# A tail of five token tiles, rearranged into a pipeline with part of its mixing on GpSimd

## What was changed

In one round t, the mixing of tile t + 1, the projection, residual and norm of tile t, the router's matmuls of tile t - 1 and the routing of tile t - 2 now share the engines. The square of the DeltaNet row, the product of bonus and v, and the norm, gain and gate of the DeltaNet half go to GpSimd; the mixed rows are written over `v_tm` and `z_tm`. The projection is issued in two halves, with the next tile's gate between them. The wait for the second load of x (`x_again`) moves from ahead of the loop to the first residual.

```diff
 # TensorE
-            tail_pe(0, True)
-            for t in range(1, NT - 1):
-                tail_pe(t, True)
-            tail_pe(NT - 1, False)
+            oT_pe(0)
+            for t in range(NT):
+                if t + 1 < NT:
+                    yT_pe(t + 1)
+                pe.wait_ge(*s_oT.act.at(f"oT{t}1"))
+                mix_pe(t, 0)
+                if t + 1 < NT:
+                    gate_pe(t + 1)
+                mix_pe(t, 1)
+                if t:
+                    h2T_pe(t - 1)
+                if t + 1 < NT:
+                    oT_pe(t + 1)
+                if t:
+                    logits_pe(t - 1)
+            h2T_pe(NT - 1)
+            logits_pe(NT - 1)
 # GpSimd (new)
+            for t in range(NT):
+                S.begin(t)
+                pool.wait_ge(*s_mix.dve.at("sum", t))
+                yg = y_g[:, t, :]
+                nc.gpsimd.tensor_tensor(tz, yg, yg, ALU.mult).then_inc(*S.tick("gsq"))
+                if t:
+                    pool.wait_ge(*s_mix.dve.at("gn", t - 1))
+                nc.gpsimd.tensor_tensor(by_head(tv, RD), by_head(v_tm[:, t, :], RD), bonus[:, t, :].unsqueeze(2).to_broadcast([P, RH, RD]), ALU.mult).then_inc(*S.tick("vb"))
+                pool.wait_ge(*s_mix.dve.at("rs", t))
+                nc.gpsimd.tensor_tensor(by_head(tz, GD), by_head(yg, GD), t_st[:, 24:28].unsqueeze(2).to_broadcast([P, GH, GD]), ALU.mult).then_inc(*S.tick())
+                pool.wait_ge(*S.so_far())
+                nc.gpsimd.tensor_tensor(by_head(tz, GD), by_head(tz, GD), gng.unsqueeze(1).to_broadcast([P, GH, GD]), ALU.mult).then_inc(*S.tick())
+                pool.wait_ge(*S.so_far())
+                nc.gpsimd.tensor_tensor(z_tm[:, t, :], tz, z_tm[:, t, :], ALU.mult).then_inc(*S.tick("oz"))
 # ScalarE
-            tail_act(0, True)
-            for t in range(1, NT - 1):
-                tail_act(t, True)
-            tail_act(NT - 1, False)
+            for t in range(NT):
+                oT_act(t)
+                if t + 1 < NT:
+                    mix_act(t + 1)
+                if t >= 2:
+                    pick_act(t - 2)
+                square_act(t)
+                root_act(t)
+                if t:
+                    h2T_act(t - 1)
+            pick_act(NT - 2)
+            h2T_act(NT - 1)
+            pick_act(NT - 1)
 # VectorE
-            dve.wait_ge(x_again, 32)
...
-            tail_dve(0, 0)
-            for t in range(1, NT - 1):
-                tail_dve(t, 1)
-            tail_dve(NT - 1, 1, False)
+            for t in range(NT):
+                if t + 1 < NT:
+                    mix_dve(t + 1, 0)
+                if t >= 2:
+                    pick_dve(t - 2)
+                if t == 0:
+                    dve.wait_ge(x_again, 32)
+                x2_dve(t, 0)
+                if t + 1 < NT:
+                    mix_dve(t + 1, 1)
+                x2_dve(t, 1)
+                h2_dve(t)
+            pick_dve(NT - 2)
+            pick_dve(NT - 1)
 # transfers: the first expert's weights, then the second's
-            sp.wait_ge(*s_mix.dve.at("o", NT - 1))
+            sp.wait_ge(*s_mix.dve.at("gn", NT - 1))
+            sp.wait_ge(*s_mix.pool.at("oz", NT - 1))
...
-            sp.wait_ge(*s_tail.pe.at("mix1", NT - 1))
+            sp.wait_ge(*s_oT.pe.at(f"mix{NT - 1}1"))
```

More of the change, by code:

```diff
@@ L207, in program @@
         tl = fm[:, 0:8, :].rearrange("p a b -> p (a b)")
-        o_tm, oT, h2, h2T = tl[:, 0:D], quad(tl[:, D:2 * D], P), tl[:, 2 * D:3 * D], quad(tl[:, 3 * D:4 * D], P)
+        tv, tz, oT, h2, h2T = tl[:, 0:RW], tl[:, RW:D], quad(tl[:, D:2 * D], P), tl[:, 2 * D:3 * D], quad(tl[:, 3 * D:4 * D], P)
         ta, tb = tl[:, 4 * D:4 * D + 512], tl[:, 4 * D + 512:5 * D]
+        x_add = bias_row[:, 0:512]
         cst = fm[:, FM_Q2:FM_Q2 + 4, :].rearrange("p a b -> p (a b)")
@@ L267, in program @@
         gzero, lora_in, rzero, rstate_in, rstate_out = sem("gzero"), sem("lora_in"), sem("rzero"), sem("rstate_in"), sem("rstate_out")
+        s_oT, s_pick = ST("oT", False), ST("pick", True)
         s_mix, s_tail, s_route, s_fin = ST("mix", True), ST("tail", True), ST("route", False), ST("fin", False)
@@ L439, in _ @@
             keep_rows(NT - 2)
-            sp.wait_ge(*s_tail.pe.at("mix1", NT - 1))
+            sp.wait_ge(*s_oT.pe.at(f"mix{NT - 1}1"))
             for i in range(2):
                 sp.dma_start(e_home[1][i], w_dram[i][:, 1, :]).then_inc((ga_in, up_in)[i][1], 16)
+            keep_rows(NT - 1)
             sp.dma_start(bias_row[:, :], A["final_norm_g"].partition_broadcast(P)).then_inc(fin_in, 16)
-            keep_rows(NT - 1)
-            sp.wait_ge(*s_tail.pe.at("logits", NT - 1))
+            sp.wait_ge(*s_oT.pe.at(f"logits{NT - 1}"))
             sp.wait_ge(h2_out, 16 * NT)
@@ L986, in _, with yT_pe @@
             pe.sem_inc(*s_mix.pe.open())
[L988 to L992, removed]
+            def yT_pe(t):
+                s_mix.pe.begin(t)
+                if t:
+                    pe.wait_ge(*s_mix.dve.at("gn", t - 1))
                 for ft in range(FT):
-                    m = nc.tensor.transpose(ps[0][:, P * ft:P * (ft + 1)], y_fm[:, ft, P * it:P * (it + 1)], ident)
+                    m = nc.tensor.transpose(ps[0][:, P * ft:P * (ft + 1)], y_fm[:, ft, P * t:P * (t + 1)], ident)
@@ L995, in mix_pe, with gate_pe @@
                 m.then_inc(*s_mix.pe.tick("yT"))
[L996 to L1002, removed]
-                    for k in range(4):
[L1004 to L1014, removed]
+            def gate_pe(t):
+                pe.wait_ge(*s_mix.dve.at("yc", t))
+                nc.tensor.matmul(ps[0][:, :], fm[:, FM_LORA + 1, P * t:P * (t + 1)], g2w, start=True, stop=True).then_inc(*s_mix.pe.tick("gate"))
@@ new lines, in oT_pe, with mix_pe @@
+            def oT_pe(t):
+                S.begin(t)
+                pe.wait_ge(*s_mix.dve.at("gn", t))
+                pe.wait_ge(*s_mix.pool.at("oz", t))
+                for b, half in enumerate((v_tm, z_tm)):
+                    for k in range(4):
+                        m = nc.tensor.transpose(ps[1 + b][:, P * k:P * (k + 1)], half[:, t, P * k:P * (k + 1)], ident)
+                    m.then_inc(*s_oT.pe.tick(f"oT{t}{b}"))
+            def mix_pe(t, b):
+                if t:
+                    pe.wait_ge(*s_tail.dve.at(f"x2{b}", t - 1))
+                for k in range(KD):
+                    m = nc.tensor.matmul(ps[3 + b][:, :], oT[:, k, :], wout[:, k, 512 * b:512 * (b + 1)], start=k == 0, stop=k == KD - 1)
+                m.then_inc(*s_oT.pe.tick(f"mix{t}{b}"))
@@ L1015, in tail_pe, with h2T_pe @@
+            def h2T_pe(t):
+                pe.wait_ge(*s_tail.dve.at("h2", t))
                 for b in range(2):
@@ L1017, in tail_pe, with logits_pe @@
                         m = nc.tensor.transpose(ps[5 + b][:, P * k:P * (k + 1)], h2[:, P * (4 * b + k):P * (4 * b + k + 1)], ident)
-                    m.then_inc(*S.tick(f"h2T{b}"))
-                pe.wait_ge(*s_tail.act.at("h2T1", it))
+                    m.then_inc(*s_oT.pe.tick(f"h2T{t}{b}"))
+            def logits_pe(t):
+                pe.wait_ge(*s_oT.act.at(f"h2T{t}1"))
+                if t:
+                    pe.wait_ge(*s_pick.dve.at("el", t - 1))
                 for k in range(KD):
                     m = nc.tensor.matmul(ps[7][:, 0:GROUPS + NE], h2T[:, k, :], rw_[:, k, :], start=k == 0, stop=k == KD - 1)
-                m.then_inc(*S.tick("logits"))
-            mix_pe(0)
+                m.then_inc(*s_oT.pe.tick(f"logits{t}"))
+            yT_pe(0)
+            gate_pe(0)
             pe.wait_ge(wout_in, 16)
             pe.wait_ge(router_in, 16 * 4)
-            tail_pe(0, True)
-            for t in range(1, NT - 1):
-                tail_pe(t, True)
-            tail_pe(NT - 1, False)
+            oT_pe(0)
[11 more added lines that the diff above has]
+                    oT_pe(t + 1)
+                if t:
+                    logits_pe(t - 1)
+            h2T_pe(NT - 1)
+            logits_pe(NT - 1)
             S = s_route.pe
-            pe.wait_ge(*s_tail.dve.at("last", NT - 1))
+            pe.wait_ge(*s_pick.dve.at("last", NT - 1))
             ranks, ohf, bef = ps[0][:, 0:NE * (NT + 1)], ohs.rearrange("p t e -> p (t e)"), before.rearrange("p t e -> p (t e)")
@@ L1217, in _ @@
                 slot_pool(it)
+            pool.wait_ge(cst_in, 16 * 4)
+            pool.wait_ge(*s_route.act.at("silz"))
+            S = s_mix.pool
+            pool.sem_inc(*S.open())
+            by_head = lambda ap, n: ap.rearrange("p (h n) -> p h n", n=n)
+            for t in range(NT):
+                S.begin(t)
+                pool.wait_ge(*s_mix.dve.at("sum", t))
+                yg = y_g[:, t, :]
+                nc.gpsimd.tensor_tensor(tz, yg, yg, ALU.mult).then_inc(*S.tick("gsq"))
+                if t:
+                    pool.wait_ge(*s_mix.dve.at("gn", t - 1))
[6 more added lines that the diff above has]
```

(153 more changed lines are left out.)

## What the kernel has to compute

```python
# per token; y_scan, bonus, gate, v: RWKV, 8 heads x 64;  o, z: DeltaNet, 4 heads x 128
yn  = (y_scan - mu) * rsqrt(var + LNX_EPS) * lnx_g + lnx_b        # mu, var per head
o_r = (yn + bonus) * gate                                         # gate = sigmoid(gl) @ g2
o_g = rms_norm(o, gdn_norm_g) * silu(z)
x   = x + g1 * (concatenate([o_r, o_g]) @ w_out)                  # 1024 x 1024
h   = rms_norm(x, norm2_g) * (1 + sc2) + sh2
# router: top-1 of 4 groups, then top-2 of the 8 experts in it, with gates
grp_p    = softmax(h @ router_group_w + b);   e_logits = h @ router_expert_w + b
# every (token, choice) is sorted to its expert; 32 gated-MLP experts of 3 x 2 MB
yb = (silu(xi @ wg[e]) * (xi @ wu[e])) @ wd[e]
```

## Where the time went without the edit

| What | us |
|---|---|
| Median of 3 executions | 1883.65 (1879.39 to 1887.02) |
| The profiled execution: its own time | 1881.62 |
| The profiled execution: span of the trace | 1879.8 |
| TensorE busy | 1459.7 (78% of the span) |
| VectorE busy | 746.6 (40%) |
| ScalarE busy | 600.7 (32%) |
| GpSimd busy | 232.6 (12%) |

### Profiler output for the unedited kernel

One profiled execution on the slowest core, in us unless ns is written; L12 is line 12 of the kernel. 1 busy time (PEld: TensorE's weight loads), 2 busy tenths in 40 slices (PEclk: granted clock), 3 DMA queues, 4 the chain that ended last, 5 costly groups with the idle time before them and its releaser, 6 DMA issues.

```text
span 1879.8 us, 47971 instructions
## 1 busy us (share of the span) xinstructions
PE 1459.7 (78%) x19736; PEld 1079.3 (57%) x19737; DVE 746.6 (40%) x1838; ACT 600.7 (32%) x1439; POOL 232.6 (12%) x413
## 2 busy tenths in 40 slices
PE   4999999969998488899898466737878766667880
PEld 2655566458887377777776243425656555445660
DVE  3000060135664476767775545441212212111226
ACT  3000024645555455556554022111212211111223
POOL 1000000021110332323330000010101101000112
PEclk9999998979999799999999777759989979777995
DMA  9433307100000000000000300346895999999984
GB/s 354 123 123 130 132 10 263 39 12 18 8 2 1 7 2 2 2 12 3 2 15 8 157 23 11 146 165 223 343 402 216 392 408 400 411 406 401 400 312 173
DMA packets 87159, 294.08 MB, mean 156 GB/s; under 512 B 20504, under 2 KB 33560, under 8 KB 78715
## 3 DMA queue, kind: packets, MB, share of 16 engines
q1 hardware_dynamic: 80270, 272.56, 38.0%
q0 software_dynamic: 4176, 12.72, 2.0%
q10 hardware_dynamic: 2592, 7.08, 1.1%
HBM read 269.27 MB, written 23.07 MB: 156 GB/s over the span
## 4 chain that ended last, share of the span: by engine, by line
PE 32%; DMA 14%; DVE 11%; issue 5%; ACT 2%; DVEq 0%; ACTq 0%; POOL 0%; SPq 0%; POOLq 0%
DMA ring<-in_expert_up 7%; PE ps L1062 7%; PE ps L1074 4%; PE ps L1012 4%; DMA fm<-in_expert_up 3%; PE ps L603 3%; PE ps L612 2%; PE ps L818 2%; PE ps L1045 2%; PE ps L856 1%; DMA hT<-in_expert_down 1%; DMA x<-in_x_sample 1%; DVE ring L1794 1%; PE ps L866 1%; PE ps L1021 1%
## 5 line engine op out<-in xcount | busy, mean ns | idle before, releaser
L527 PE MATMUL ps<-hT,ring 128*128 128x320 f32 x704 | 196.4, 438 | 8.4 <-ACT hT L1274 5.5
L527 PEld LDWEIGHTS ps<-hT,ring 128*128 128x128 f32 x704 | 134.9, 193 | 76.2 <-issue 18.4
L1361 ACT COPY ring<-ps 64x256 f32<-64x256 f32 x300 | 110.1, 367 | 193.4 <-PE ps L603 189.8
L1639 ACT ACT_TABLE_LOAD x54 | 69.3, 1283 | 301.9 <-DVE vz L2224 301.9
L1062 PE MATMUL ps<-fm,vz 128*32 128x128 f32 x3456 | 120.6, 304 | 49.9 <-DMA fm<-in_expert_gate 19.7
L1062 PE MATMUL ps<-ring,vz 128*32 128x128 f32 x3456 | 114.2, 295 | 56.2 <-issue 26.9
L2224 DVE COPY vz<-ps 32x256 f32<-32x256 f32 x216 | 90.3, 418 | 155.6 <-PE ps L1074 150.6
L1062 PEld LDWEIGHTS ps<-fm,vz 128*32 128x32 f32 x3456 | 108.6, 123 | 66.9 <-DMA fm<-in_expert_gate 23.4
L1062 PEld LDWEIGHTS ps<-ring,vz 128*32 128x32 f32 x3456 | 103.6, 119 | 74.1 <-issue 36.8
L1794 DVE COPY_PREDICATED ring<-tab,ps 128x256 f32<-128x256 int32 x150 | 66.8, 445 | 174.1 <-PE ps L612 174.1
L603 PE MATMUL ps<-ring 128*64 128x64 f32 x2400 | 105.6, 233 | 15.6 <-DVE ring L1794 6.0
(11 more groups left out here) (373 smaller groups left out, 2497.3 us busy)
## 6 DMA issues: line engine op xcount, KB each, us to landing
fm<-in_expert_gate SPq DMA_DIRECT2D x16, 2048.0 KB, 17.3
fm<-in_expert_up SPq DMA_DIRECT2D x16, 2048.0 KB, 21.7
hT<-in_expert_down SPq DMA_DIRECT2D x16, 2048.0 KB, 23.4
ring<-in_expert_gate SPq DMA_DIRECT2D x16, 2048.0 KB, 17.3
ring<-in_expert_up SPq DMA_DIRECT2D x16, 2048.0 KB, 21.1
fm<-in_expert_down SPq DMA_DIRECT2D x16, 2048.0 KB, 23.4
x<-in_ada_w SPq DMA_DIRECT2D x8, 2048.0 KB, 11.0
ring<-in_w_in SPq DMA_DIRECT2D x7, 2048.0 KB, 8.0
```

What stands on the lines that cost most here:

```text
L527: m = nc.tensor.matmul(ps[2 * (job % 2) + g][:, 0:HALF], ring[:, u, k, P * ct:P * (ct + 1)], hT[:, k, HALF * g:HALF * (g + 1)], start=k == ...
L1361: then(nc.scalar.copy(r_y[rows, :, rows], ps[0][rows, 0:256].rearrange("p (s n) -> p s n", n=RD)), f"y{k}_{it}")
L1639: nc.scalar.activation(e_h[p], ps[2 + p][:, 0:P], ACT.Silu).then_inc(*S.tick("silu"))
```

## Expected

The prediction saw one chain through five token tiles, overlapped by nothing, at 36.3 us a tile. Earlier start 10, plus four rounds 40, minus longer end 5, gave 45 us saved: 1840 us, between 1825 and 1858.

## Timing with the edit

New time over old: 0.9699, so faster.

| What | before, us | after, us |
|---|---|---|
| Median of 4 executions | 1882.9 (1879.39 to 1887.02) | 1826.41 (1825.03 to 1827.32) |
| Span of the profiled execution | 1879.8 | 1825.5 |

The ratio after to before is 0.9699, with a 95% interval of 0.9677 to 0.972.

What follows compares the result with a forecast made beforehand.

Steps and rivals of the forecast that it cites:

- Four rounds save 4 x 10 = 40 us.: Rounds between the five tiles' projections: each falls from 36.3 us to 25 to 26 us, 40 us saved in all.
- The line of a round: Steps in series per round: residual 1.4, square/root/table load 3, copies 1.3, router 3.6, transposes 1, then projection 15 us.
- nearly level: VectorE in a round: some 21 us of work plus the wait for the copies, against 25 to 26 us.
- GpSimd's five operations fit in the shadow.: Operations moved to GpSimd, about 1.3 us each against 0.69 on VectorE, were to add nothing to a round.
- The first projection no longer waits for the reload of x: Start of the tail: the first projection can start with w_out, about 10 us earlier; only the first residual waits.
- The end gets longer: Last projection to last gate: 19 us become about 24, as ScalarE serves tile 3's routing before tile 4's copies.
- The experts' stage: Experts after the routing: first loads and start move with the routing, and the stage keeps its 569 us.
- The way to slower that was named: Experts' clock falls from 0.88 to 0.81: 569 us become 618, ending at 1888 us; slower by over 0.5%: 0.02.

## Looking back

### Why the prediction came out as it did

The forecast was 1840 us, a gain of 45 us, and the range of 1825 to 1858 us held the 1826.4 us only at its edge; the gain was 56.5 us. The main cause is the one it named, the order, in which the norm, the router and the routing of other tiles run beside a projection: with the old order, the wait for x ahead of the loop again and GpSimd's part kept, the kernel took 1881.07 us, as before (1881.28 us), and with the new order and none of the mixing on GpSimd 1830.94 us. So the order was worth 50 us or more, and GpSimd's part a few. One size and part of a reason were off.

- **"Four rounds save 4 x 10 = 40 us."** They saved 48.1 us (145.2 to 97.1), and this is the term that was mis-sized. The 25 to 26 us that were forecast for a round, against 36.3 before, are those of a full one. The two full ones took 26.3 and 27.1 us where before they took 37.2 and 37.4, so the step was right for them. The last one has no mixing in it, before as after, and saved 9.3 us (33.7 to 24.4). The excess is the first one's: it has neither a router's matmul nor a routing in it, took 19.3 us in place of 36.9 and saved 17.6. Its granted clock was 1.00; in the run without GpSimd's last three operations it was 0.84 in this round, and the round took 22.1 us, so some 2.8 us of the excess hang on the clock. A pipeline over five tiles is filling or draining for a good part of its time, and those rounds have to be counted by themselves.
- **The line of a round.** It was written as residual, norm, copies, router, transposes and then the projection of 15 us, with VectorE "nearly level". In the round of tile 3 the trace has the same first part (9.5 us), and then VectorE for 17.5 us in the projection's place; TensorE was done 1.7 us earlier. So the path was wrong in its second part. The length came out close only because the two were close, and 2.6 us of VectorE's 17.5 are the lengthening of the next item, which the forecast did not have.
- **"GpSimd's five operations fit in the shadow."** They do not stand in the line for long by themselves, but they stretched three operations of VectorE that do, from 0.69 to 1.41, 1.64 and 1.64 us. With GpSimd's last three operations of each tile left out, the three were 0.69 us again and the two full rounds 1.7 and 1.9 us shorter, at the same granted clock. The Trainium skill, page SBUF - State Buffer, section Who interferes with whom, has VectorE's second SBUF read shared with GpSimd: an instruction of VectorE with two SBUF inputs contends with one of GpSimd that reads SBUF, the shared port is locked by one of them at a time, and the order of issue decides which one blocks. The trace agrees: VectorE's L2149 was given at 1138.51 us and ended at 1139.92, 0.55 us after GpSimd's L1257 was done at 1139.37, while a subtraction from PSUM beside GpSimd's L1252 and a reduction with one input beside its L1255 took their plain 0.69 us. So moving five operations to GpSimd bought little: with all five on VectorE in the new order the tail was 2.3 us longer and the kernel 4.5 us.
- **"The first projection no longer waits for the reload of x", 10 us.** The size was right (9.2 us), the reason only in part. Before, the projection did wait for x, but over VectorE and the gate of tile 1 (L997, at 1062.71 us), which stood ahead of it on TensorE. With the wait for x put back ahead of the loop in the changed kernel, the first half of the projection still started with `w_out`, at 1055.8 us, and the first tile's last multiply came only 2.9 us later. So in the new order most of the 9.2 us is kept without moving the wait, as the gate now stands behind the first half. What moving the wait alone would give in the old order was not tried.
- **"The end gets longer", 5 us.** It was 3.9 us (19.1 to 23.0), and the reason was right: on the chain the router's matmul of tile 3 starts at 1173.51 us, and the copies of tile 4, behind tile 3's routing on ScalarE, at 1180.96.
- **The experts' stage** moved with the routing and kept its length: 634.1 us from the count to the end against 636.3, at the same granted clock of 0.88 in its 569 us. The way to slower that was named, a fall of that clock to 0.81, did not come.

With the measured terms the sum is 9.2 + 48.1 - 3.9 + 2.2 - 1.3 = 54.3 us, the difference of the spans.

### What to carry to other kernels

When a chain of short steps on several engines repeats over tiles, ask first which steps could run beside another tile's long one, and give each engine an order that allows it: here that was worth 50 to 55 us, while moving work to a spare engine in the old order was worth nothing. Cost such a pipeline round by round, with the filling and draining rounds apart, and follow each engine's line through the round in its own order: in the round of tile 3 TensorE was busy for 22.3 us of 27.1 and VectorE for 19.5, and yet VectorE came last, since it had to wait for the transposes behind the router's matmul. Work given to GpSimd was not free for VectorE when both read two operands from SBUF at that moment; put it where VectorE reads PSUM, reduces, or waits.

### What the runs showed of the hardware that was not expected

VectorE and GpSimd, both multiplying or adding 128 x 512 float32 from SBUF, took turns: 1.41 to 1.65 us for VectorE's operation instead of 0.69, and 1.54 to 1.61 us for GpSimd's, where two other multiplies of this shape (L1252, L1255), beside VectorE's work on PSUM and its reductions, took 1.04. The side that issued first was not slowed: VectorE's L2148, given 0.04 us ahead of GpSimd's L1257, took 0.69 us, and L1257 took 1.54.

TensorE's granted clock in the tail rose from 0.75, where it was busy for 122.6 us of 186, to 0.85, where it was busy for 105.3 us of 134, and its short groups gained by it: the eight transposes of tile 1's mixed row took 1.95 us before and 1.10 after. Of the 48 us of the four rounds this is a small part. An estimate from the groups of TensorE that still stand on the chain: half a projection took 7.13 us in the first round at a clock of 1.00, and 10.12 us in the same round of the run without GpSimd's last three operations, at 0.84; the router's matmul took 3.33 to 3.51 us three times, where it took 3.65 before; the last projection took 15.80 us for 16.25. Together that is some 4 us.

With GpSimd's last three operations left out, other experts are picked, and the stretch from the count to the end took 24.0 us less for 57 blocks than for 54 (610.1 against 634.1 us); the granted clock in 569 us of it was 0.92 against 0.88. So its time is not set by the number of blocks alone; what sets it was not tried.
